# Sine layers of the filters first, norm and transposes of x inside the filter stage, first projection behind them

**Trace summary.** The page is one execution under the profiler, slowest core; times in us unless marked ns, Lnnn a source line. Parts: engine busy times, 40 slices in busy tenths (PEclk is TensorE's granted clock), DMA queues, the critical chain, the costliest instruction groups (busy, mean ns, idle before and its releaser), DMA issues.

```text
span 1378.8 us, 17218 instructions; the slowest of 8 cores (1363.2 to 1378.8 us)
## 1 busy us (share of the span) xinstructions
PE 1153.3 (84%) x5432; PEld 497.9 (36%) x5432; DVE 486.3 (35%) x746; ACT 660.4 (48%) x983; POOL 44.1 (3%) x56
## 2 busy tenths in 40 slices
PE   1357888787777776877999998669999999999997
PEld 0232333343222222223444444234444444444443
DVE  3654444244553444566334436560020011011002
ACT  4975666473554654566222226566405514603621
POOL 0020000000000020000001100000000000000000
PEclk9999999789998978899999999889999999999999
DMA  8479113733733569615935309974324314413401
GB/s 239 109 162 125 56 61 82 178 115 44 174 120 101 181 135 175 156 62 137 190 41 61 32 0 206 254 258 142 103 91 142 135 61 140 153 67 100 168 16 46
DMA packets 110631, 166.12 MB, mean 120 GB/s; under 512 B 23115, under 2 KB 72493, under 8 KB 109999
## 3 DMA queue, kind: packets, MB, share of 16 engines
q1 hardware_dynamic: 62480, 134.35, 29.7%
q0 software_dynamic: 48064, 30.67, 18.3%
HBM read 153.73 MB, written 50.33 MB: 148 GB/s over the span
## 4 chain that ended last, share of the span: by engine, by line
PE 65%; DMA 12%; ACT 7%; issue 7%; DVE 7%; SPq 1%; DVEq 0%; ACTq 0%
PE ps L789 16%; PE ps L802 16%; PE ps L557 5%; DVE arena L1108 5%; DMA bd<-arena 4%; PE ps L753 4%; PE ps L757 4%; DMA h_scratch<-arena 4%; PE ps L743 2%; PE ps L747 2%; DMA arena<-x 2%; DMA dk<-arena 2%; PE ps L663 2%; ACT arena L953 2%; PE ps L664 2%
## 5 line engine op out<-in xcount | busy, mean ns | idle before, releaser
L789 PE MATMUL ps<-arena 128*128 128x512 bf16 x1024 | 223.7, 381 | 1.4 <-ACT arena L1062 1.4
L802 PE MATMUL ps<-arena 128*128 128x512 bf16 x1024 | 221.7, 379 | 0.0
L1105 DVE TENSOR_TENSOR arena<-ps,arena 128x1024 bf16<-128x1024 f32 (+1 forms) x128 | 122.5, 958 | 217.0 <-ACT arena L827 103.6
L827 ACT ACTIVATE arena<-ps 128x512 bf16<-128x512 f32 (+1 forms) x208 | 124.3, 598 | 138.5 <-PE ps L753 88.8
L1117 DVE RECIPROCAL stats<-stats 128x1 f32<-128x1 f32 (+2 forms) x60 | 9.6, 160 | 425.5 <-ACT stats L827 425.5
L789 PEld LDWEIGHTS ps<-arena 128*128 128x128 bf16 x1024 | 100.6, 98 | 123.7 <-issue 4.3
L802 PEld LDWEIGHTS ps<-arena 128*128 128x128 bf16 x1024 | 100.2, 98 | 120.8
L830 ACT ACTIVATE tabj<-ps 128x1024 bf16<-128x1024 f32 x32 | 32.8, 1026 | 201.9 <-PE ps L802 198.3
L557 PE MATMUL ps<-arena 128*128 128x512 bf16 x384 | 99.5, 407 | 7.6 <-DVE arena L1108 4.7
L827 ACT ACTIVATE ps<-ps 128x512 f32<-128x512 f32 x128 | 74.6, 583 | 60.9 <-PE ps L789 60.5
L1105 DVE TENSOR_TENSOR arena<-arena 128x512 bf16<-128x512 f32 (+4 forms) x88 | 83.2, 946 | 32.2 <-DMA arena<-x 18.8
(11 more groups left out here) (134 smaller groups left out, 1343.8 us busy)
## 6 DMA issues: line engine op xcount, KB each, us to landing
arena<-wff_bf_scratch SPq DMA_DIRECT2D x64, 512.0 KB, 3.2
arena<-x SPq DMA_DIRECT2D x32, 512.0 KB, 9.1
wff_bf_scratch<-w_ff POOLq DMA_DIRECT2D x16, 512.0 KB, 30.8
dk<-arena SPq DMA_DIRECT2D x32, 256.0 KB, 2.0
arena<-dk SPq DMA_DIRECT2D x32, 256.0 KB, 5.9
dz<-arena SPq DMA_DIRECT2D x32, 256.0 KB, 2.0
arena<-dz SPq DMA_DIRECT2D x32, 256.0 KB, 4.1
bd<-arena SPq DMA_DIRECT2D x32, 256.0 KB, 2.2
```

What stands on the lines that cost most here:

```text
L789: m = pe.matmul(psb(4 + f % 4), w1b[n % 3][:, k, (f % 2) * 128:(f % 2) * 128 + 128], hnT[:, k, tb * 512:(tb + 1) * 512], start=(k == 0), s ...
L802: m = pe.matmul(psb(2 * s + half), fT[:, f, q * 128:(q + 1) * 128], wff2[:, f, half * 512:(half + 1) * 512], start=(f == 0), stop=(f == 31))
L827: return ac.activation(out=o, in_=in_, func=func, bias=bias, scale=scale)
L1105: return ve.tensor_tensor(out=o, in0=a, in1=b, op=op)
```

**Timings so far.**

| what | before |
|---|---|
| median of 3 executions | 1381.07 us |
| profiled execution: its own time, its span (slowest core) | 1380.31 us, 1378.8 us |
| TensorE busy over the span | 1153.3 us (84%) |
| ScalarE busy | 660.4 us (48%) |
| VectorE busy | 486.3 us (35%) |
| TensorE busy in 0 to 80 us | 25.85 us |
| TensorE busy in 100 to 240 us | 119.21 us |
| DMA share, 80 to 120 us | 1.07 |
| spans of the eight cores | 1363.2 to 1378.8 us |

**Task.**

```python
def rmsnorm(x, g):
    r = x * lax.rsqrt(jnp.mean(x * x, axis=-1, keepdims=True) + EPS)
    return r * g

# filters, L = 2048 positions, 2 orders x 2 directions x 512 channels
h = jnp.sin(f1 * (feats @ w1 + b1))            # 33 -> 64
h = jnp.sin(f2 * (h @ w2 + b2))                # 64 -> 64
h = (h @ w3).reshape(L, 2, 2, 512)             # 64 -> 2048
h = h * (jnp.exp(-t * deltas) + DECAY_SHIFT)
h = h * lax.rsqrt(jnp.sum(h * h, axis=(0, 2), keepdims=True) + EPS)

# per layer: x is (2048, 1024) for one core
xn = rmsnorm(x, g_pre_mix)
p = xn @ w_in                                  # 1024 -> 4608: gate branch, x1, x2, v, gates
x1, x2, v = split(short_conv(p_b))
z = x1 * fft_conv(v, h[order 0]); z = x2 * fft_conv(z, h[order 1])
...                                            # gating branch, merge, squared-ReLU MLP
```

**Change tried.** The opening holds the four hidden layers, the split of the weights, half of the split of the hidden layer and the sums of squares of tiles 0 to 7. The other squares, all the scaling, the transposes and the copies to xnT (on VectorE now, not on ScalarE) are at steps 1 to 19 of the filter loop, which has 45 steps. The units of the first projection are at steps 20 to 40. All 16 x tiles have buffers of their own and are loaded ahead, and the load of w3 comes before them; the root is taken over eight tiles at a time instead of four. The table FT moves to GpSimd's queue behind the scaling of eight tiles, IT to the end of the filters; the conversions of the MLP weight are dealt out 5, 3, 3, 3, 2 instead of 6, 4, 6. The weights wbU and wbV are loaded earlier.

```diff
+X_AT = [i + 1 if i < 8 else i + 2 for i in range(NT)]
+U_AT = [20, 23, 26, 29, 32, 35, 38, 40]
+T_AT = [26, 28, 32, 34, 38, 40, 43]
+STEPS = 45
-hy_bank = lambda u: 0 if 8 <= u < 18 and u % 2 else 5
+hy_bank = lambda u: 0 if 7 <= u < 18 and u % 2 else 5
-        xt = ring(64, 4, [128, D], F32) + ring(164, 4, [128, D], F32)
-        xs = ring(80, 4, [128, D], BF16)
+        xt = [t for o in (112, 32, 64, 164) for t in ring(o, 4, [128, D], F32)]
+        xs = ring(80, 2, [128, D], BF16)
...
# SyncE
+            sp.dma_start(out=w3[0:64, :], in_=fw3_d).then_inc(w3_ld, 16)
+            sp.dma_start(out=w3[64:128, :], in_=fw3_d).then_inc(w3_ld, 16)
             for i in range(NT):
-                wait_past(sp, s1_xs, i - 7)
-                sp.dma_start(out=xt[i % 8], in_=x[i * 128:(i + 1) * 128, :]).then_inc(xt_ld[i % 8], 16)
+                wait_past(sp, xt_ld[i % 8], 16 * (i // 8))
+                sp.dma_start(out=xt[i], in_=x[i * 128:(i + 1) * 128, :]).then_inc(xt_ld[i % 8], 16)
...
-            sp.dma_start(out=FT, in_=FT_d).then_inc(tab_ld, 16)
-            sp.dma_start(out=IT, in_=IT_d).then_inc(tab_ld, 16)
...
# GpSimd's queue
-            pl.wait_ge(s1_sq, 12)
+            pl.wait_ge(s1_xs, 4)
             projection(0)
-            pl.wait_ge(s1_sq, NT)
             projection(1)
-            convert_ff1(0, 6)
+            pl.wait_ge(s1_xs, 8)
+            pl.dma_start(out=FT, in_=FT_d).then_inc(tab_ld, 16)
+            convert_ff1(0, 5)
+            pl.wait_ge(s1_xs, NT)
             pl.dma_start(out=wsT, in_=wsT_d).then_inc(gate_ld, 16)
+            pl.dma_start(out=wbU, in_=w_in_v[:, :, 0:512]).then_inc(gate_ld, 16)
+            pl.dma_start(out=wbV, in_=w_in_v[:, :, 512:1024]).then_inc(gate_ld, 16)
+            convert_ff1(5, 8)
+            pl.wait_ge(f_A, 32)
+            pl.wait_ge(f_sq, 32)
+            pl.dma_start(out=IT, in_=IT_d).then_inc(tab_ld, 16)
             pl.wait_ge(hy_p, 8)
             projection(2)
-            pl.wait_ge(f_A, 32)
-            pl.wait_ge(f_sq, 32)
-            pl.dma_start(out=wbU, in_=w_in_v[:, :, 0:512]).then_inc(gate_ld, 16)
-            pl.dma_start(out=wbV, in_=w_in_v[:, :, 512:1024]).then_inc(gate_ld, 16)
+            convert_ff1(8, 11)
             pl.wait_ge(lp_b, 2)
-            convert_ff1(6, 10)
+            convert_ff1(11, 14)
             pl.wait_ge(iv_w, 16)
             pl.wait_ge(lp_b, 34)
-            convert_ff1(10, 16)
+            convert_ff1(14, 16)
...
# TensorE, the filter loop
-                pe.wait_ge(s1_cp, NT)
-                for w in range(39):
+                for w in range(STEPS):
                     if w < 32:
                         filter_products(w)
-                    if w == 2:
+                    if w - 1 in X_AT:
+                        s1_trans(X_AT.index(w - 1))
+                    for half in range(2):
+                        if w - half in U_AT:
+                            if w == U_AT[0]:
+                                pe.wait_ge(s1_cp, NT)
+                            hy_half(U_AT.index(w - half), half)
+                    if w == U_AT[0] + 1:
                         hy_edges(0)
-                    if 2 <= w < 34 and (w - 2) % 4 < 2:
-                        hy_half((w - 2) // 4, (w - 2) % 4)
                     if 2 <= w < 34:
                         filter_norm(w - 2)
                     if ALAG <= w < 32 + ALAG:
                         filter_step_one(w - ALAG)
-                    if w >= 11 and (w - 11) % 4 == 0:
-                        hy_trans((w - 11) // 4)
+                    if w in T_AT:
+                        hy_trans(T_AT.index(w))
...
# ScalarE, the opening
+            def hidden_layers():
+                hidden_layer(0, 0)
+                filter_weights(0)
+                hidden_layer(0, 1)
+                filter_weights(1)
+                x_square(0)
+                x_square(1)
+                hidden_layer(1, 0)
+                x_square(2)
+                x_square(3)
+                hidden_layer(1, 1)
+                for i in range(4, 8):
+                    x_square(i)
+                x_root(0)
# ScalarE, the filter loop
+                    if w < 8:
+                        x_square(8 + w)
+                    if w == 8:
+                        x_root(1)
...
# VectorE, the opening
+            def hidden_layers():
+                biases()
+                hidden_in(0, 0)
+                hidden_out(0, 0)
+                filter_weights(0)
+                hidden_in(0, 1)
+                hidden_out(0, 1)
+                hidden_in(1, 0)
+                filter_weights(1)
+                for part in range(5):
+                    hidden_split(0, part)
+                hidden_out(1, 0)
+                hidden_in(1, 1)
+                hidden_out(1, 1)
# VectorE, the filter loop
                     if w < 32:
                         filter_scale(w)
-                    if w >= 4 and w % 4 == 0:
-                        hy_unit(w // 4 - 1)
+                    if 1 <= w < 6:
+                        hidden_split(1, w - 1)
+                    if w in X_AT:
+                        x_scale(X_AT.index(w))
+                    if w - 2 in X_AT:
+                        x_copy(X_AT.index(w - 2))
+                    if w - 2 in U_AT:
+                        hy_unit(U_AT.index(w - 2))
```

More of the change, by code:

```diff
@@ L154, in build_program @@
         fc = [colp[:, C_F1:C_F1 + 1], stats[:, S_F16:S_F16 + 1]]
-        hr = ring(64, 4, [128, 2, 2 * 512], BF16)
-        sqr = ring(80, 2, [128, 1024], BF16)
+        hr = ring(48, 4, [128, 2, 2 * 512], BF16)
+        sqr = ring(160, 2, [128, 1024], BF16)
         fE = ring(84, 2, [128, 512], F32)
@@ L295, in sync_program @@
             sp.dma_start(out=featsT, in_=featsT_d).then_inc(small_ld, 16)
+            sp.dma_start(out=w3[0:64, :], in_=fw3_d).then_inc(w3_ld, 16)
+            sp.dma_start(out=w3[64:128, :], in_=fw3_d).then_inc(w3_ld, 16)
             for i in range(NT):
-                wait_past(sp, s1_xs, i - 7)
-                sp.dma_start(out=xt[i % 8], in_=x[i * 128:(i + 1) * 128, :]).then_inc(xt_ld[i % 8], 16)
-                if i == 1:
+                wait_past(sp, xt_ld[i % 8], 16 * (i // 8))
+                sp.dma_start(out=xt[i], in_=x[i * 128:(i + 1) * 128, :]).then_inc(xt_ld[i % 8], 16)
+                if i == 3:
                     sp.dma_start(out=gpmRow, in_=rowp_d[:, R_GPM:R_GPM + 1024].partition_broadcast(128)
@@ L303, in sync_program @@
                     sp.dma_start(out=sel, in_=sel_d).then_inc(norm_ld, 16)
-                if i == 2:
-                    sp.dma_start(out=w3[0:64, :], in_=fw3_d).then_inc(w3_ld, 16)
-                    sp.dma_start(out=w3[64:128, :], in_=fw3_d).then_inc(w3_ld, 16)
                 if i == 7:
@@ L320, in sync_program @@
                 store_A(a, Dk[a % 2][:, ORD[a // 2], :])
+                if a == 16:
+                    sp.wait_ge(s1_xs, NT)
+                    sp.dma_start(out=skipRow, in_=rowp_d[:, R_SKIP:R_SKIP + 1024].rearrange("a (o c) -> (a o) c", o=2)
+                                 ).then_inc(skip_ld, 16)
+                    sp.dma_start(out=gainRow, in_=rowp_d[:, R_GAIN:R_GAIN + 512].partition_broadcast(128)
+                                 ).then_inc(skip_ld, 16)
             wait_stores(sp, stA_st, 32)
             sp.wait_ge(f_hp, 64)
+            sp.wait_ge(f_nm, 32)
             for q in range(4):
@@ L471, in s1_trans @@
                 for k in range(8):
-                    t = pe.transpose(psT(6 + i % 2, 8)[:, k, :], xs[i % 4][:, k * 128:(k + 1) * 128], ident[:])
+                    t = pe.transpose(psT(6 + i % 2, 8)[:, k, :], xs[i % 2][:, k * 128:(k + 1) * 128], ident[:])
                 t.then_inc(s1_tr, 1)
@@ L484, in hidden_layer @@
                         pe.matmul(psb(2 * t + 1), fw2, fs1[t], start=True, stop=True).then_inc(f_p2, 1)
-            def norm_and_hidden_layers():
+            def hidden_layers():
                 pe.wait_ge(small_ld, 64)
                 pe.wait_ge(consts, 6)
[L489 to L496, removed]
+                for k in range(4):
+                    hidden_layer(k // 2, k % 2)
             def filter_products(w):
                 s, o = w // 2, w % 2
-                cols = slice(ORD[s] * 128, ORD[s] * 128 + 128)
+                cols = slice(s * 128, s * 128 + 128)
+                if w % 16 == 0:
+                    pe.wait_ge(f_hs, 5 * (w // 16) + 5)
                 for d in range(2):
@@ L553, in hy_half @@
                         pe.wait_ge(hy_wb[g], 32)
-                    wait_past(pe, hy_ob, u - 1 if 9 <= u < 18 else u)
+                    wait_past(pe, hy_ob, u - 1 if 7 <= u < 18 else u)
+                    if u == 7:
+                        pe.wait_ge(f_h, 64)
                 t0 = half * 1024 + tg2 * 512
@@ L571, in filters_and_first_projection @@
             def filters_and_first_projection():
-                pe.wait_ge(f_hs, 10)
                 pe.wait_ge(f_wa, 3)
@@ L575, in filters_and_first_projection @@
```

(106 more changed lines are left out.)

**Effect.** The kernel now needs 1.2% less time.

| | before | changed |
|---|---|---|
| median of 12 executions | 1382.24 us | 1364.93 us |
| ratio, 95% interval | | 0.988, 0.9857 to 0.9903 |
| profiled execution: own time, span (slowest core) | 1380.31, 1378.8 us | 1365.72, 1364.2 us |
| spans of the eight cores | 1363.2 to 1378.8 us | 1353.4 to 1364.2 us |
| TensorE, ScalarE, VectorE busy | 1153.3, 660.4, 486.3 us | 1153.7, 638.0, 495.2 us |

The kernel is 1.2% faster, some 17 us. A few executions that a disturbed die lengthened are in the medians of the first row and are left out of the ratio.

A forecast was written before the change was run, and what follows sets the result against it. It took the opening as 96 us of TensorE mostly waiting, then a filter stage bound by TensorE and its exchange with VectorE. Sum: 1381 - 29 (filter stage) + 6 (DMA) = 1358 us, range 1340 to 1379.

The forecast's parts named there:

- The first filter scaling at 53 us.: Opening: with only four layers, weights, half the splits and squares in front, the first filter scaling comes 43 us earlier.
- 20 steps take about 80 us, to 133.: Start of the filter loop: steps carrying the x work and no projections take near 4.0 us each, ending at 133 us.
- Twelve steps with four units, 53 us.: Filter loop after the x work: twelve steps with four projection units at 4.4 us take 53 us, to 186.
- The last units at 8.4 us each: the stage ends near 221.: End of filter stage: last units on one PSUM bank pair run serially, about 8.4 us each; end near 221, against 250.
- DMA: I give back 6 us.: Weight casts and conversions under all the stores, three conversions and a table on the second projection: 6 us given back.
- The slower way, near 1395 us.: Filter loop: casts hold every store over 5.17 us, 32 steps run at about 6 us, TensorE's clock falls; slower 0.05.

The follow-up runs named there:

- reordering run: Changed kernel with the projection's half units put behind filter_norm and filter_step_one of the same step on TensorE, instead of before them: 1356.17 us, ratio 0.9811.

**Why the prediction was right, and where its sum was wrong.**

The forecast was 1358 us, within 2% the likeliest; 1364.93 us was measured, ratio 0.988. The direction and the size came out, but the closeness is luck: two terms were wrong and nearly cancelled. The filter stage was to end 29 us earlier and ended 2.6 us earlier; the DMA traffic was to cost 6 us elsewhere, and the later stages gained 13.3.

**The main cause of the outcome.** The change starts the filters 42 us earlier and gives nearly all of it back in the same stage, because the first projection starts later and its units run one behind another. The first projection has eight units on one pair of PSUM banks until the last filter product, each going through TensorE, ScalarE and VectorE before the next may begin. Before, they were spread over the filter loop from 100.5 us on, one in four steps of 17.65 us, and only 20.9 us lay between the last product and the column norms. Now they start only when all of x is transposed, at 138.8 us, and the eight take 105.1 us, 13 each; 49.5 us lie behind the last product. So the column norms come 2.6 us earlier (243.9 us instead of 246.5). The runs bear this out. Putting the half units behind the step-one matmuls, an exchange of order on TensorE alone, shortened the eight to 92.6 us and the kernel to 1356.17 us (ratio 0.9811, its interval clear of the changed kernel's). A second PSUM pair from unit 5 on took 5.0 us from the tail (ratio 0.984, its interval overlapping the changed kernel's). Packing the units at every second step, in the new order, did not help: 107.2 us for the eight, 1375.14 us. One way out was not tried: half of the units read only the first 1,024 tokens, whose tiles are transposed at half of the x steps, yet the program lets the first unit wait for all sixteen tiles.

**"The first filter scaling at 53 us."** Right: 54.37.

**"20 steps take about 80 us, to 133."** They took 84.4 us, to 138.8. The steps themselves were sized well; what the stores' waits add stood in no step but in the 6 us for DMA below. With all weight traffic but that of the first two projections taken away, ScalarE waited for a store on no core and the projection began at 129.8 us, some 75 us behind the first scaling, 3.8 us a step where 4.0 was forecast. The traffic costs 9.0 us here.

**"Twelve steps with four units, 53 us."** Right: 55.6 us from the first projection matmul to the last product.

**"The last units at 8.4 us each: the stage ends near 221."** This is the step that failed: 35 us were forecast behind the last product, and 49.5 were measured. It summed a unit's own parts, two halves, ScalarE's part and VectorE's. But in the program's order of each engine, which the timelines show kept, step-one matmuls and their evictions stand between a unit's parts and themselves wait behind the unit before: on the slowest core ScalarE idled for 6.44 us before one such eviction. TensorE waited 2.7, 2.6 and 5.9 us for the unit before. The units came 12.6 to 14.1 us apart, and the stage ended at 243.9 us. That the order is most of it the exchange on TensorE shows, since it has the same parts: for the eight units 88 us were forecast, 105.1 measured, and 92.6 with the exchange. Behind the last product it left 43.2 us; what the rest over 35 is made of was not taken apart.

Of the clock: on the slowest core the granted clock was 0.84 of full over 200 to 240 us, with TensorE busy for 26.4 us of the 40, and 1.00 over 139 to 194 us, with TensorE busy for 46.5 of the 55. The half units behind the three waits took 3.46, 3.23 and 3.57 us instead of 1.89, 4.6 us more in all. The slower halves add to the spacing of the units and are the smaller part of it: on core 3 the half behind the same first wait of 2.74 us took 1.89 us, and the next unit still began 12.5 us later, against 14.1 on the slowest core. Behind the longest wait, 5.87 us, the half unit was the slowest of them, 3.57 us; behind the waits of 1.3 to 1.9 us it took 1.89. In the reordering run (slowest core) the first two of these half units took 1.89 us, one with no wait and one behind 1.12 us, and the third 3.50, behind 4.67 us.

**"DMA: I give back 6 us."** Wrong in sign. The traffic beside the filters cost 8.8 us at the column norms, but the stages behind them gained 13.3. With wbU and wbV loaded beside the filters and not beside the second projection, that stage took 65.2 us instead of 70.7; moved back behind the third projection's weights, with the tables FT and wsT, it took 72.3. What sets this stage is how long ScalarE waits for its first dz stores: about 7 us before, 2 in the changed kernel and 11 with this traffic moved back; none with no conversions beside the stage, which then took 61.8 us. And the hour of the traffic counts beside its amount: with the units at every second step the same loads as in the changed kernel fell on these stores, ScalarE waited some 10 us and the stage took 73.5. So part of the 5.5 us gained may be owed to the long wait behind the last product, in which the table IT and other loads pass while no dz store is under way.

With two conversions instead of six beside the second loop, the stretch from the gating to that loop's end took 179.6 us instead of 186.5; with the old deal put back 189.0, with ten there 192.9. Three kernels with the changed kernel's deal took 180.9 to 183.1, so up to half of the 6.9 us gained may be spread between executions. In the filter stage eight conversions cost 6.9 us, 0.9 each; eight more in the second loop cost 13.3, 1.7 each.

So the filter stage is the cheaper place for them, and of the 15.9 us by which the MLP starts earlier, 12.4 (5.5 and 6.9) came in the two stages that traffic was taken from. With all of that traffic moved out again the kernel took 1380.79 us, ratio 1.0009: the weave's lead of 11.4 us at the column norms was wholly lost again. How far the deal of the conversions alone moves the total is open: by the ratios (0.9884 and 0.988) nothing, by medians 3 us, by the profiled executions 7.5 at the start of the MLP.

The loads took longer with more conversions beside them: in the second loop, 485 to 600 us, a 256 KB load of dk landed in 4.1 us (median) beside two conversions, in 9.2 beside six with the old deal put back, and in 16.3 beside ten.

**The slower way, near 1395 us.** It had every store held at over 5.17 us and the steps at 6. (Its own 32 x 2 us on top of 1358 make 1422; the forecast was 0.05 for it.) It did not come in the changed kernel. What it says of the clock the runs do show. In the kernel before, on its slowest core, ScalarE waited 5.64 us for a dk store and TensorE 6.48 us behind it:

```profile
128.06 0.59 PE L511 MATMUL ps<-arena,sel 128*2 128x512 bf16 x2
...
133.97 1.01 ACT L885 CAST arena<-ps 128x1024 bf16<-128x1024 f32 x1 [5.64 <-DMA dk<-arena]
...
135.13 0.58 PE L522 MATMUL ps<-arena,tabj 128*128 128x512 bf16 x1 [6.48 <-ACT arena L885]
135.51 0.63 PE L523 MATMUL ps<-arena,tabj 128*128 128x512 bf16 x1
...
141.70 0.38 PE L523 MATMUL ps<-arena,tabj 128*128 128x512 bf16 x1
```

Behind that wait the matmuls took 0.63 us instead of 0.38 for some 3.5 us, and the granted clock was 0.83 over 120 to 140 us (TensorE busy for 12.5 us of the 20) against 1.00 over 140 to 220 (71.7 of 80). Steps of about 6 us came with a lower clock in the run with the units at every second step, whatever held them there: 6.4 us a step from the first projection matmul to the last product, and a granted clock of 0.77 to 0.89 over 160 to 180 and over 180 to 200 us on all eight cores. In the reordering run, at 4.1 us a step, it was 1.00 over 160 to 180 us on seven cores, with TensorE busy for 17.0 to 18.2 us of the 20, and 0.83 on the eighth, where it was busy for 11.8. In the changed kernel dk stores did land in a median of 7.2 us instead of 2.0, but the program lets three be under way at once, and ScalarE waited for them for 7.2 to 11.3 us in all on the eight cores.

**What to carry to other kernels.**

Work taken off the front is worth only what the next serial resource lets through: before counting it, take the units that now start later, see which buffer they share, and time one full round of that buffer from a trace with everything that stands between its parts in each engine's order. A wait for a shared buffer belongs behind the instructions of the same step that other engines need; swapping these two took some 9 us off the kernel, half of what the whole change brought. And background traffic is to be priced by the stage that it lies beside, and by the stores that are under way when it comes: the same conversion cost 0.9 us beside the filters and 1.7 beside the second loop.

**What was not expected of the hardware.**

The PSUM copy of a transposed tile, 128x1024 bf16, took ScalarE 0.96 us before (1.91 us a pair) and takes VectorE 0.68 us in the changed kernel, where 1.1 had been forecast. Scaling a tile of x, f32 from SBUF and of the same shape, takes VectorE 1.28 us, so the copy out of PSUM was the cheaper of the two.
